# mLSTM values projected with tokens as the moving side and transposed, tokens tiled 128, 128, 16

### What is the reference?

```python
q, k, v, ig, fg, og, z = _split(u @ w_in, B_SIZES)      # widths 1024 1024 2048 8 8 2048 2048
qk = silu(causal_conv(concatenate([q, k]), conv_w, conv_b))
# 8 heads, keys of 128, values of 256; a = cumsum(log_f), li = log_i
D = where(causal, a[..., :, None] - a[..., None, :] + li[..., None, :], -inf)
qk = einsum('bhtd,bhsd->bhts', q_, k_) * exp(D - m_t[..., None])
num = ... + einsum('bhts,bhse->bhte', qk, v_)
den = ... + qk.sum(axis=-1)
h = num / maximum(abs(den), exp(-m_t))[..., None]
h = rmsnorm(sigmoid(og) * h, h_gain)
return (h * silu(z)) @ w_out
```

### Which lines change?

Values are projected like the other groups: weights stationary, 272 tokens moving, 16 groups of 128 features, two for a panel. DVE evicts each group with the roots into a `gate_tmp` tile. One turn later PE transposes it into one `work` bank, three transposes by the new `TILES3` (128, 128, 16 tokens), and another turn later ACT copies the bank into the value tile, which keeps its layout with the short tile last. The maps, exponentials and sums of the decay stage, and the transposes of the gates, go by `TILES3` too, so the key tiles see 272, 144 and 16 queries. The roots of this layer are no longer turned. The sums wait for the last copy of ACT.

```diff
 TILES1 = [(0, META), (META, P), (META + P, P)]
+TILES3 = [(0, P), (P, P), (2 * P, META)]
...
-            return {"A0": TILES1, "B": TILES1, "C": TILES1, "A1": TILES1, "S0": TILES2, "S1": TILES2}.get(norm[1])
+            return {"A0": TILES1, "C": TILES1, "A1": TILES1, "S0": TILES2, "S1": TILES2}.get(norm[1])
...
-            lay.v_groups = [Group(name, "v", 3 * x + t, "copy", s, lay.v[0:r, t, x * 256:x * 256 + 256], t, 256, t0,
-                                  cols=slice(0, 256), turned=True, rows=slice(0, r), on=copier())
-                            for x in range(8) for t, (t0, r) in enumerate(TILES1)]
+            lay.v_groups = [Group(name, "v", c, "value", s, n=N1) for c in range(16)]
...
-            column_panels(W, 2048, lay.v_groups, per=3)
+            column_panels(W, 2048, lay.v_groups)
...  (PE)
+                if g.kind == "value" and lag == 1:
+                    bank = work.take(pe, g.key, "turned")
+                    pe.wait_ge(copied_dve, g.key)
+                    for t, (t0, n) in enumerate(TILES3):
+                        i = do.transpose(bank[0:n, t * P:t * P + P], gate_tmp.of(g.key)[:, t0:t0 + n], C("ident"))
+                    i.then_inc(*turned.mark(g.key))
...  (PE, decay_sums)
-                    for g in B.v_groups[-2:]:
-                        pe.wait_ge(copied_dve if g.on == "dve" else copied_act, g.key)
-                    for t, (s0, n) in enumerate(TILES1):
+                    pe.wait_ge(copied_act, B.v_groups[-1].key)
+                    for t, (s0, n) in enumerate(TILES3):
...  (ACT)
+                if g.kind == "value" and lag == 2:
+                    bank, at = work.of(g.key, "turned"), slice(g.m * P, g.m * P + P)
+                    act.wait_ge(turned, g.key)
+                    do.copy(B.v[:, 0:2, at], bank[:, 0:2 * P].rearrange("p (t n) -> p t n", n=P))
+                    do.copy(B.v[0:META, 2, at], bank[0:META, 2 * P:3 * P]).then_inc(*copied_act.mark(g.key))
+                    work.empty((g.key, "turned"), copied_act, g.key)
...  (DVE)
+                if g.kind == "value" and lag == 0:
+                    evict(g, gate_tmp.take(dve, g.key)[:, 0:g.n])
+                    gate_tmp.empty((g.key,), turned, g.key)
```

More of the change, by code:

```diff
@@ L1001, in stage @@
                         turn_roots(g.arg)
+                if g.kind == "value" and lag == 1:
[4 more added lines that the diff above has]
+                    i.then_inc(*turned.mark(g.key))
                 if g.kind == "bias" and lag == 3 and g.m == 1:
-                    for t, (t0, n) in enumerate(TILES1):
+                    for t, (t0, n) in enumerate(TILES3):
                         bank = work.take(pe, g.key, "turned", t)
@@ L1879, in stage @@
                     if g.m == 1 and lag == 3:
-                        for t, (_, n) in enumerate(TILES1):
+                        for t, (_, n) in enumerate(TILES3):
                             dve.wait_ge(gate_turned, t)
```

### What does the profiler show before the change?

How to read it: one execution, slowest core, us unless ns; L and a number is a source line. 1 busy time by engine, 2 the same in 40 slices (tenths; PEclk the granted TensorE clock), 3 DMA queues, 4 the chain that set the end, 5 groups by cost and what they waited for, 6 DMA issues and landing times.

```text
span 1676.2 us, 29971 instructions
## 1 busy us (share of the span) xinstructions
PE 1562.2 (93%) x12210; PEld 1449.5 (86%) x12210; DVE 1167.6 (70%) x2072; ACT 868.8 (52%) x1717; POOL 262.1 (16%) x259
## 2 busy tenths in 40 slices
PE   3988889999999989889989999999999999999986
PEld 2977889988899988779878989999998989999986
DVE  3786684467766888356775589776866679776864
ACT  3576554255545633345764245665454345666453
POOL 1122120022212112011221111112012111112011
PEclk9999999999999999999999899999999999999988
DMA  6521656535445531226329364443548455443631
GB/s 153 133 89 58 130 125 147 109 102 98 130 133 168 157 98 51 76 54 148 102 76 177 110 151 150 128 126 103 200 134 166 142 130 152 127 126 102 207 127 51
DMA packets 258083, 207.12 MB, mean 124 GB/s; under 512 B 76846, under 2 KB 250625, under 8 KB 257818
## 3 DMA queue, kind: packets, MB, share of 16 engines
q1 hardware_dynamic: 248998, 200.80, 43.8%
q10 hardware_dynamic: 8948, 4.40, 1.6%
HBM read 204.14 MB, written 1.05 MB: 122 GB/s over the span
## 4 chain that ended last, share of the span: by engine, by line
PE 62%; DVE 22%; ACT 7%; DMA 4%; issue 3%; ACTq 1%; POOL 1%; SPq 0%; POOLq 0%; DVEq 0%
PE psum L926 60%; DVE weights_lo L1768 8%; DMA weights<-in_b_w_in 2%; ACT weights_hi L1348 2%; PE psum L1065 2%; ACT normed_hi L1445 1%; DVE normed_lo L1923 1%; DVE residual L1903 1%; ACT squares L1443 1%; DVE neg_max L2102 1%; DVE arena L1936 1%; DVE arena L1941 1%; DMA weights<-in_w_in 1%; DVE squares L2098 1%; DVE arena_rounded L2081 1%
## 5 line engine op out<-in xcount | busy, mean ns | idle before, releaser
L926 PE MATMUL psum<-normed_hi,weights_hi 128*128 128x256 f32 (+1 forms) x1872 | 560.4, 299 | 27.0 <-issue 10.4
L926 PE MATMUL psum<-normed_lo,weights_hi 128*128 128x256 f32 (+1 forms) x1872 | 539.0, 288 | 0.0
L926 PE MATMUL psum<-normed_hi,weights_lo 128*128 128x256 f32 (+1 forms) x1872 | 538.7, 288 | 0.0
L1768 DVE TENSOR_TENSOR weights_lo<-weights,weights_hi 128x1024 fp32r<-128x1024 f32 (+1 forms) x374 | 459.6, 1269 | 84.8 <-ACT weights_hi L1348 84.0
L1348 ACT CAST weights_hi<-weights 128x1024 fp32r<-128x1024 f32 (+1 forms) x374 | 372.9, 1037 | 124.5 <-PE psum L926 72.1
L926 PEld LDWEIGHTS psum<-normed_hi,weights_hi 128*128 128x128 f32 x1872 | 359.8, 192 | 42.8 <-issue 29.9
L926 PEld LDWEIGHTS psum<-normed_lo,weights_hi 128*128 128x128 f32 x1872 | 359.4, 192 | 1.8
L926 PEld LDWEIGHTS psum<-normed_hi,weights_lo 128*128 128x128 f32 x1872 | 359.6, 192 | 0.0
L926 PE MATMUL psum<-arena_rounded,weights_hi 128*128 128x256 f32 (+1 forms) x1536 | 296.0, 294 | 19.1 <-DVE arena_rounded L2081 5.2
L926 PE MATMUL psum<-arena 128*64 128x128 f32 (+15 forms) x2120 | 254.5, 309 | 15.6 <-DVE arena L2329 8.9
L926 PEld LDWEIGHTS psum<-arena_rounded,weights_hi 128*128 128x128 f32 x1536 | 246.6, 195 | 25.8 <-DVE arena_rounded L2081 7.8
(11 more groups left out here) (257 smaller groups left out, 1781.5 us busy)
## 6 DMA issues: line engine op xcount, KB each, us to landing
weights<-in_w_in SPq DMA_DIRECT2D x56, 1024.0 KB, 5.4
weights<-in_b_w_in SPq DMA_DIRECT2D x32, 1024.0 KB, 9.1
weights<-in_c_w_in SPq DMA_DIRECT2D x16, 1024.0 KB, 5.6
weights<-in_a_w_in SPq DMA_DIRECT2D x12, 1024.0 KB, 5.4
weights<-in_w_up SPq DMA_DIRECT2D x12, 1024.0 KB, 5.1
weights<-in_w_in SPq DMA_DIRECT2D x34, 256.0 KB, 4.6
weights<-in_a_w_in SPq DMA_DIRECT2D x32, 256.0 KB, 4.7
weights<-in_a_w_out SPq DMA_DIRECT2D x8, 1024.0 KB, 5.2
```

What stands on the lines that cost most here:

```text
L926: return do.matmul(out, lhsT, rhs, start=start, stop=stop, skip_group_check=True)
L1768: do.tensor_tensor(lo(p)[:, c, :], raw(p)[:, c, :], hi(p)[:, c, :].bitcast(F32), ALU.subtract) \
```

### How long did it take before?

| | |
|---|---|
| median of 3 runs | 1675.72 us (1674.74 to 1680.56) |
| the profiled execution | 1678.04 us, of which the span of instructions is 1676.2 us |
| PE busy | 1562.2 us (93%) |
| DVE, ACT, POOL busy | 1167.6, 868.8, 262.1 us |
| mean granted clock of TensorE | 0.972 of full speed |
| moved by DMA | 207.12 MB |

### What was expected?

PE was taken to bound the value and decay stages; -8.1 us (value) and -8.4 us (decay) made -16.5 us, from 1678.04 to 1661.5 profiled, 1659 us as median of runs, range 1651 to 1668.

### Did it help?

The edit saved 0.86% of the run time.

The changed kernel took 1663.95 us (median of 4 runs, 1659.45 to 1665.94), the kernel before 1678.14 us (4 runs) beside it: ratio 0.9914, 95% interval [0.9896, 0.9933], 14 us less. The forecast, 1659 us in a range of 1651 to 1668, had the direction right and the range held; its 16.5 us were a little too much. Two of its terms were off in opposite directions, and part of the gain came from a place where it had put nothing. The profiled execution took 1665.55 us, its span 1663.7.

The account below looks back on a forecast made before the run.

Parts of the forecast that it names:

- Rival 5: Value and decay stages: PE's time is not what ends last, so no change, 1675.7 us; chance 0.05.
- +6.5 us: Value stage: cost of 48 added PE transposes at 0.136 us each; bounds 5.2 and 13.1 us.
- Rival 2: Value stage: transposes run alone at 0.273 us each, 6.6 us less gain, 1665.5 us; chance 0.07.
- The wait at v1: Value stage: PE waits for cuts, eviction and transposes before panel v1, starting it at 258.3 us; +3.5 us.
- The wait of 0.9 us at v5: Value stage: v5's slow load lands at 283.8 us, PE can start it at 288.0, done with v4 about 287.
- Nothing before it changes: Before panel v1's landing at 254.02 us: the change leaves everything there as it was.
- Rival 1: Value stage: DMA bounds it at 8.2 us a panel, no gain there, 1667.5 us; chance 0.16.
- rival 4: Value stage: eviction behind the cut halves PE's clock at every panel, slower, 1686 us; chance 0.05.
- The decay stage: Sums save 0.76 us a head, maps about 0.3: 1.05 us a head, -8.4 us for eight heads.
- 3.07 for six: Decay stage before: the last two trios of sums, six matmuls, take 3.07 us, 1.5 us a trio.
- Rival 3: Decay stage: short tile saves little, each switch paid in full, -5 us, 1662.5 us; chance 0.07.
- the removed turning ... nothing: q/k stage: no longer turning the norm's roots gains nothing, since PE waits for weights there.

Follow-up runs that it names:

- Experiment 3: The changed kernel with PE's transposes and ACT's copies of the value groups each one turn later; 1660.3 us, ratio 0.9881 to the kernel before.
- experiment 11: The changed kernel with 48 small 16 x 16 products added at the start of PE's program; 1664.0 us.
- 9: The changed kernel with 192 small 16 x 16 products added at the start of PE's program; 1679.8 us.
- 10: The changed kernel with 192 small 16 x 16 products added near the end of PE's program, in the last layer; 1684.7 us.
- Experiment 12: The changed kernel with 72 small 16 x 16 products added at the start of PE's program; 1667.3 us.
- Experiment 4: The changed kernel with each head's six 128-row sum matmuls first, then the three 16-row ones together; 1660.1 us, ratio 0.9883 to the kernel before.
- experiment 5: The changed kernel with the removed turning of the roots put back as work that nothing reads; 1662.5 us, ratio 0.9908 to the kernel before.
- Experiment 7: The changed kernel with value panels 1 and 2 swapped in loading and projecting; 1660.4 us, ratio 0.9895 to the kernel before.

### Why was the prediction right, and where its terms were off?

**What bounds the kernel** held: PE ended last in both stages before and after, its waits at v1 and at the drain apart, so matmuls taken out showed in the time. Rival 5 falls.

**The value stage: -9.4 for -8.1.** The 24 matmuls of a group at 0.126 us came out to the digit (3.03 us). A transpose cost 0.11 us and not 0.136, so 48 cost 5.2 us instead of 6.5: the term "+6.5 us" was mis-sized by taking eight in a row with their entry; its own lower bound, 128 columns' pace, was right. The groups of PE and of the two copying engines, value stage after (busy us, mean ns):

```profile
L1005 PE MATMUL psum<-const,gate_tmp 128*128 128x128 f32 x31 | 6.2, 277 | 0.4 <-DVE gate_tmp L1793 0.4
L1005 PE MATMUL psum<-const,gate_tmp 128*16 128x128 f32 x16 | 4.5, 282 | 0.0
...
L1388 ACT COPY arena<-psum 128x256 f32<-128x256 f32 x15 | 5.5, 367 | 14.4 <-PE psum L1005 14.4
L1389 ACT COPY arena<-psum 16x128 f32<-16x128 f32 x15 | 3.7, 249 | 0.0
...
L1793 DVE TENSOR_TENSOR gate_tmp<-psum,rstd 128x272 f32<-128x272 f32 x15 | 6.6, 441 | 20.7 <-PE psum L925 20.7
```

A transpose's duration is 277 ns, near the 273 of the earlier trace rows. The Trainium skill ("TensorE: Matmul & The Clock Gate", Part 4: PE-mode transpose) gives about 275 ns, measured with bf16; the duration of these fp32 ones agrees, but as a price it doesn't hold here, since three of them take 0.33 us. Rival 2 falls, and with it that reading. The copy of the 16 rows, which had no row, takes 0.25 us, within its bound.

The wait at v1 was read rightly to 0.2 us: the forecast had the first matmul 4.3 us behind the landing, it came 4.48 behind it. Experiment 3 shows that this order is its cause. The longer stretch at half clock was costed at nothing, and that was too little: PE lost about 4.9/2 us of work in it against 3.4/2 before, 0.7 us. That the longer wait is what made it longer is not shown: in experiment 11 the wait is longer still, 5.5 us, and the half clock lasts 3.5. The wait of 0.9 us at v5 did not come: its load landed at 278.8, not 283.8, while PE was in v4, because all the loads had moved with v1's. It does come where the loads are as slow as before or slower: 1.0 us in 9 and 10, 1.2 in 12, and even 0.4 in 11. Experiment 12, beside the 0.4 of the drain (285 to 315 us: what for, total us, times, longest):

```profile
PE psum L1008 <- DVE gate_tmp L1796: 1.6, 2, 1.2
```

So the term had its mechanism right on a narrow margin, and what failed under it was "Nothing before it changes". The drain cost 0.64 us for 0.8. Rival 1 falls with 155 GB/s and no waits behind v1, and rival 4 with a clock of 0.96.

**The decay stage: 0.62 us a head for 1.05.** This step failed, and it is the term's size, not its mechanism: the new trios took 1.22 us for a forecast of 1.21. What was too high is the price of before. The forecast read the last two trios as "3.07 for six". But that is where the last record ends, 371.03; the projection behind it starts at 370.79 by the same timeline, so those trios occupy 2.83 us and the three 4.23, not 4.39 (0.16 us):

```profile
370.79 0.37 PE L926 MATMUL psum<-normed_hi,weights_hi 128*128 128x272 f32 x1
```

The same was done to the maps, where "plus about 0.1" was added to a stretch that already ran from start to start (0.1 us). And a change of rows was overlooked. Before, the floor's 8 rows were followed by a tile of 16 rows; now 128 rows follow them (0.65 us from the floor's start to the trio for 0.57). With 0.03 us on the three new trios and some 0.05 us at the entries of the projections that makes up the 0.43 us. Experiment 4 confirms the kind of cost. Rival 3 came true in half: its mark was "19.5 us or more" a head, it was 19.42, and its sum for the stage, -5, fits better than the forecast's -8.4.

**"Nothing before it changes"** was wrong by 2.5 to 3.6 us (86.5 to 87.6 for 90.1 in the kernels with the short program), in the gain's direction: the q/k stretch got shorter with the program. The step "the removed turning ... nothing" held (experiment 5). No row of the profile before could have shown the effect of the program's length.

So that -16.5 was met by 14.2 is in part luck, a sum of errors that cancel: decay 4 short, value stage 1.3 and the loads 2.5 to the good, and a scatter of the rest of the kernel that no stage explains.

### What carries over to other kernels?

Take prices from start to start, not from start to the end of the last record: on a pipelined engine the last one's tail lies beside the next, and the kernel before looks more expensive than it is. When a change swaps the order of tiles, count what changes at both ends of each sequence too. And a late stage that waits for another engine should not stand in a queue ahead of the first work of a slowly loaded panel; one turn more of lag was free here.

### What was not expected of the hardware?

- A load's time hangs on the length of the program that it runs in: 1 MB of the mLSTM weights (the same load, the 43rd) took 7.8 to 8.1 us with 29,719 to 29,911 instructions, 8.7 to 8.8 with 29,971 and 30,007, and 9.1 to 9.3 with 30,487, also where the added ones come long after it.
- Panels of this matrix are slow, and every fourth, about 1 KB past a multiple of 4 KB in its row, is slower: mostly 8 to 9 us, 10 to 12 for the one behind a slow one, and 12 to 15 for the slow one, against medians of 4.8 to 5.6 us for 1 MB of the other weight panels. Experiment 7 shows that the offset, and not the place in the order, decides. The rows of this matrix are 8,208 columns, 32,832 bytes apart. The Trainium skill ("DMA: Bandwidth & Descriptors", Latency and other measured facts) reports slow copies at row pitches of 2 MiB and more and nearly the full rate at 512 KiB; this pitch is far below those. No run here changed it, and the cause stays open.
- A change between 16 and 128 rows of fp32 weights costs 0.15 us of PE on average (experiment 4). From 8 to 16 rows none shows: in the kernel before the floor's second record takes 0.23 us to the first tile's start, as long as between equal rows, and 0.32 us after, where 128 rows follow.
